# First attention: scores in both row halves, values in both column halves, and key chunks added ahead of the sums

## The chip, the cores and the metric
One core of a Trainium2 chip runs the kernel. The metric is the device time of one execution in microseconds, the median of several runs. The profile is of one execution.

## The reference
Two transformer blocks and a mixture of experts are computed in float32 on 528 tokens (16 meta tokens and 512 real ones, width 1024). The change touches only the attention of the first layer: 16 heads of 64, with stick-breaking weights.

```python
def stick_breaking_attention(q, k, v):
    """q, k, v: (B, H, T, Dh). Strictly causal stick-breaking weights:
    A[t,s] = sigmoid(z_ts) * prod_{s<j<t} (1 - sigmoid(z_tj)), z = q.k/sqrt(d)."""
...
        z = jnp.einsum('bhqd,bhkd->bhqk', qb.astype(jnp.float32), kf) * scale
        q_pos = q0 + jnp.arange(BLOCK_Q)
        past = key_pos[None, :] < q_pos[:, None]
        log_keep = jnp.where(past, jax.nn.log_sigmoid(-z), 0.0)
        after = lax.cumsum(log_keep, axis=3, reverse=True) - log_keep
        w = jnp.where(past, jnp.exp(jax.nn.log_sigmoid(z) + after), 0.0)
        return jnp.einsum('bhqk,bhkd->bhqd', w.astype(v.dtype), v)
```

So the logarithm of a weight is the score minus the sum of softplus of the scores over this key and all later ones.

## The kernel before
The instructions of each engine are written out by hand in the order in which the engine runs them; semaphores are the only order between engines. Activations lie transposed, features on the 128 partitions and tokens along the row.

The first attention takes the heads in eight pairs, `pair(i, s)`. A pair's queries (`A_q`), keys (`A_k`) and values (`A_v`) are one weight block of 128 features each: head 0 of the pair is on partitions 0 to 63, head 1 on 64 to 127. `qkv(i, s, j)` makes them by a `product` of 48 matmuls (eight chunks, three terms of a high and low split in rounded float32, two halves of 264 tokens) in `psG`; VectorE's `stage` scales them out. They are made a pair ahead: while a pair's heads are worked on, the next pair's three products stand between their steps, so that TensorE has work while other engines prepare its next input. `vt` turns the values by five transposes, and VectorE copies the result to `A_vt`.

For each head the keys are cut into five chunks (four of 128 and a tail of 16), and scores stand with keys on the partitions and queries along the row. The queries fall into three parts: 0 to 255 and the last 16 (the tail) belong to part 0 in bank 0 of `psA` (464 columns), 256 to 511 to part 1 in banks 1 and 2 (896 columns). The steps of a head are:

1. `scores` (L587): eleven calls in plain float32, queries against keys, on the 64 partitions of the head.
2. ScalarE's `exps` (L1324 to L1326): absolute value, exponential, logarithm, for part 0 and then part 1; VectorE's `softplus` (L1907) into `A_sp`; GpSimd masks the future out of it (L2692).
3. `sums` (L604, L621): matrices of minus ones, and a triangle of them, subtract the softplus sums from the scores where they lie. For later key chunks a source is read again and again with a broadcast.
4. ScalarE's `weights` (L1335): exponential into `A_w`; GpSimd masks it.
5. `values` (L630): eleven calls, weights against turned values, into the 64 partitions of the head in bank 3 of `psA`, the tail into bank 0.
6. VectorE's `outputs` (L1926, L1927) copies the result to `A_o`; this frees the banks (`a_free`) for the next head's `scores`. After a pair ScalarE and VectorE split it into a high and a low part (`O_hi`, `O_lo`) for the output projection.

Between these, ScalarE (`high`) and VectorE (`low`) split the weights that SyncE has loaded into two ring slots.

Of the kernel before, what the change touches and what calls it, by code (L numbers as in the profile page):

```python
# [33 lines left out]
P = 128  # L34
D = 1024
KC = D // P
# [61 lines left out]
def build(nc, a):  # L98
    top = ExitStack()

    def sb(name, shape, dt=F32, ctx=top):
        return ctx.enter_context(nc.sbuf_tensor(name, shape, dt))

    def sem(name):
# [42 lines left out]
    A_t = sb("A_t", [P, SP_A + SP_B], ctx=pa)  # L147
    A_sp = sb("A_sp", [P, SP_A + SP_B], ctx=pa)
    A_w = sb("A_w", [P, SP_A + SP_B], ctx=pa)
    pa.close()  # L150

    pb = ExitStack()
# [151 lines left out]
    act_own, dve_own, begun = sem("act_steps"), sem("dve_steps"), sem("steps_begun")  # L304
    n_sq, n_add, n_sum, n_r0, n_root, n_t, n_hi, n_lo = (
        sem(f"norm_{x}") for x in ("squares", "squares_added", "sums", "root", "root_refined", "scaled", "high", "low"))
    a_stage, a_vt, a_z, a_abs, a_sp, a_spm, a_cum, a_w, a_wm, a_o, a_free = (
        sem(f"stick_{x}") for x in ("staged", "vt", "scores", "softplus_log", "softplus", "masked", "summed",
                                    "weights", "weights_masked", "outputs", "free"))
    o_hi, o_lo = sem("attn_high"), sem("attn_low")  # L310
    m_r, m_t, m_hi, m_lo = (sem(f"mlp_{x}") for x in ("relu", "square", "high", "low"))
# [181 lines left out]
    def _(pe):  # L493
# [53 lines left out]

        def qkv(i, s, j, first=False):  # L550

            p = 2 * i + s
            if j != 1:
                pe.wait_ge(w_split[j // 2], use("a_qkv", p, 0) + 1)

            if j == 0 and not first:
                pe.wait_ge(a_stage, 3 * p)
            if j == 1 and not first:
                pe.wait_ge(a_vt, p)
            if j == 2:  # L560
                pe.wait_ge(a_stage, 3 * p + 1)
            product(j % 2, j // 2, (j % 2) * KC, xhi, xlo, T, ready=0 if first and j == 0 else None)

        def vt(i, s):

            par = 1

            pe.wait_ge(a_stage, 3 * (2 * i + s) + 3)
            for c in range(NT):
                w = P if c < 4 else TAIL  # L570
                mm = pe.transpose(psG[0:w, 2 * par + c // 4, (c % 4) * P:(c % 4) * P + P],
                                  A_v[:, c * P:c * P + w], ident)
            mm.then_inc(g_done, 1)

        def scores(i, s, hh, first=False):
            n = 4 * i + 2 * s + hh
            rows = slice(HD * hh, HD * hh + HD)
            q, k = A_q[rows, s, :], A_k[rows, s, :]

            if not first:  # L580
                pe.wait_ge(a_free, n)
            if hh == 0:
                pe.wait_ge(a_stage, 3 * (2 * i + s) + 3)
                pe.wait_ge(a_vt, 2 * i + s + 1)

            def z(bank, col, c, q0, q1, start=False):
                return pe.matmul(psA[:, bank, col:col + q1 - q0], k[:, c * P:c * P + P], q[:, q0:q1],  # L587
                                 start=start, stop=False, skip_group_check=True)
            z(0, 0, 0, 0, 256, True)
            z(0, 256, 1, 128, 256)  # L590
            for c in range(NT):
                mm = z(0, 384 + TAIL * c, c, 512, T)
            mm.then_inc(a_z, 1)
            z(1, 0, 0, 256, 512, True)
            z(1, 256, 1, 256, 512)
            z(2, 0, 2, 256, 512, True)
            z(2, 256, 3, 384, 512).then_inc(a_z, 1)

        def sums(i, s, hh):

            n = 4 * i + 2 * s + hh

            def take(bank, c0, c1, tri, src):
                return pe.matmul(psA[:, bank, c0:c1], tri, src, start=False, stop=False, skip_group_check=True)  # L604

            pe.wait_ge(a_spm, 2 * n + 1)
            take(0, 0, SP_A, neg_tri, A_sp[:, 0:SP_A])
            take(0, 128, 256, neg_ones, A_sp[:, 256:384])
            for c in range(1, NT):
                src = A_sp[:, 384 + TAIL * c:384 + TAIL * (c + 1)].rearrange("p (a n) -> p a n", a=1)  # L610
                mm = take(0, 384, 384 + TAIL * c, neg_ones, src.broadcast_to([P, c, TAIL]))
            mm.then_inc(a_cum, 1)
            pe.wait_ge(a_spm, 2 * n + 2)
            B = SP_A
            take(1, 0, 512, neg_tri, A_sp[:, B:B + 512])
            take(2, 0, 384, neg_tri, A_sp[:, B + 512:B + 896])
            take(1, 0, 256, neg_ones, A_sp[:, B + 256:B + 512])
            src = A_sp[:, B + 512:B + 768].rearrange("p (a n) -> p a n", a=1)
            take(1, 0, 512, neg_ones, src.broadcast_to([P, 2, 256]))
            src = A_sp[:, B + 768:B + 896].rearrange("p (a n) -> p a n", a=1)  # L620
            pe.matmul(psA[:, 1, :].rearrange("p (a n) -> p a n", a=2)[:, :, 128:256], neg_ones,  # L621
                      src.broadcast_to([P, 2, 128]), start=False, stop=False, skip_group_check=True)
            take(2, 128, 256, neg_ones, A_sp[:, B + 768:B + 896]).then_inc(a_cum, 1)

        def values(i, s, hh):
            n = 4 * i + 2 * s + hh
            rows = slice(HD * hh, HD * hh + HD)

            def pv(out, c, src, start=False, keys=P):
                return pe.matmul(out, A_vt[0:keys, s, c, rows], src[0:keys], start=start, stop=False,  # L630
                                 skip_group_check=True)
            o, B = psA[rows, 3, :], SP_A
            pe.wait_ge(a_wm, 2 * n + 1)
            pv(o[:, 0:256], 0, A_w[:, 0:256], True)
            pv(o[:, 128:256], 1, A_w[:, 256:384])
            for c in range(NT):
                keys = P if c < 4 else TAIL
                pv(psA[rows, 0, SP_A:SP_A + TAIL], c, A_w[:, 384 + TAIL * c:384 + TAIL * (c + 1)], keys=keys)
            pe.wait_ge(a_wm, 2 * n + 2)
            for c in range(3):  # L640
                pv(o[:, 256:512], c, A_w[:, B + 256 * c:B + 256 * c + 256])
            pv(o[:, 384:512], 3, A_w[:, B + 768:B + 896]).then_inc(a_o, 1)

        def pair(i, s, more=True, first=False):

            ni, ns = (i, 1) if s == 0 else (i + 1, 0)
            for hh in range(2):
                scores(i, s, hh, first=first and hh == 0)
                if more:
                    qkv(ni, ns, 2 * hh)  # L650
                sums(i, s, hh)
                if more and hh == 0:
                    qkv(ni, ns, 1)
                if more and hh == 1:
                    vt(ni, ns)
                values(i, s, hh)

        qkv(0, 0, 0, first=True)
        pe.wait_ge(s_late, 48)
        norm_sum((0, T))  # L660
        qkv(0, 0, 1, first=True)
        qkv(0, 0, 2, first=True)
        vt(0, 0)

        def both(i):
            pair(i, 0)
# [598 lines left out]
    def _(act):  # L1265
# [50 lines left out]
        def exps(n, u):  # L1316

            c0, c1 = (0, SP_A) if u == 0 else (SP_A, SP_A + SP_B)
            act.wait_ge(a_z, 2 * n + u + 1)
            if u == 0:  # L1320
                src = psA[:, 0, 0:SP_A]
            else:
# [495 lines left out]
    def _(dve):  # L1818
# [78 lines left out]
        add_square(KC - 1, (0, T))  # L1897
        low("a_qkv", 0, 1)
        norm_root((0, T))
        own.done(dve.memset(A_k[:, :, T:TP], 0.0))  # L1900


        def softplus(n, u):
# [3 lines left out]
            dve.scalar_tensor_tensor(out=A_sp[:, c0:c1], in0=src, scalar=0.0, in1=A_t[:, c0:c1],  # L1907
                                     op0=ALU.max, op1=ALU.add).then_inc(a_sp, 1)

        def stage(i, s, j):  # L1910

            dve.wait_ge(g_done, G0 + 8 * i + 4 * s + j + 1)
            dst, scale = ((A_q[:, s, :], HD ** -0.5), (A_k[:, s, 0:T], None), (A_v[:, :], None))[j]
            evicted(dst, place(j % 2)[:, :, 0:TH], (0, T), scale).then_inc(a_stage, 1)

        def vt(i, s):
            t = 8 * i + 4 * s + 3
# [4 lines left out]
        def outputs(i, s, hh):  # L1922
            n = 4 * i + 2 * s + hh
            rows = slice(HD * hh, HD * hh + HD)
            dve.wait_ge(a_o, n + 1)
            dve.tensor_copy(A_o[rows, s, 0:512], psA[rows, 3, :])  # L1926
            dve.tensor_copy(A_o[rows, s, 512:T], psA[rows, 0, SP_A:SP_A + TAIL]).then_inc(a_free, 1)  # L1927

        def outputs_low(p, s):
            dve.wait_ge(o_hi, p + 1)  # L1930
# [3 lines left out]
        def pair(i, s, more=True, nxt="a_qkv", first=False):  # L1934
# [2 lines left out]
            b = p + 2 if nxt == "a_qkv" else 0  # L1937
            for hh in range(2):
                n = 2 * p + hh
                softplus(n, 0)  # L1940
                softplus(n, 1)
                if hh == 0 and not first:
                    outputs_low(p - 1, 1 - s)
                if more:
                    stage(ni, ns, 2 * hh)
                    if hh == 0:
                        stage(ni, ns, 1)
                    else:
                        vt(ni, ns)
                outputs(i, s, hh)  # L1950
                if more:
                    low(nxt, b, hh)

        for j in range(3):
            stage(0, 0, j)
        vt(0, 0)
        low("a_qkv", 1, 0)
        low("a_qkv", 1, 1)

        def both(i):  # L1960
            pair(i, 0)
            pair(i, 1)
        pair(0, 0, first=True)
        pair(0, 1)
        repeat(dve, 1, 3, both)
        pair(3, 0, nxt="a_o")
        pair(3, 1, more=False)
        outputs_low(7, 1)
# [919 lines left out]
```

## Time and profile before

| what | us |
|---|---|
| median of 3 runs | 2917.64 (2915.21 to 2920.24) |
| profiled execution, own time | 2915.18 |
| its span | 2913.6 |
| TensorE busy in it | 2655.2 |
| VectorE, ScalarE, GpSimd busy | 1378.2, 919.4, 60.6 |
| first attention, first scores call to the output projection | 378.91 |

Times in the rows below are from the start of the span. A matmul's length holds the way through the array, so that lengths overlap; how fast matmuls follow each other is read from their starts. The granted clock is the share of 2.4 GHz that TensorE got.

### The profile page before, as it was taken

What the parts mean: (1) busy time and instruction counts of PE and PEld (TensorE: products, weight loads), DVE (VectorE), ACT (ScalarE), POOL (GpSimd) and SP (SyncE); (2) the same over time, 40 slices, a digit from 0 to 9 for tenths busy, and PEclk for the clock granted to TensorE, in tenths of its full rate; (3) what the DMA queues carried; (4) which work ended last, traced back from release to release, by engine and by line L of the source; (5) the groups of instructions that cost most, each with busy time, mean ns of one, the idle gap of its engine ahead of it and who ended that gap; (6) DMA issues with size and microseconds to landing.
All of it is one profiled execution on the core that took longest, in us unless ns stands there. A gap on an engine that the chain in (4) does not pass through costs nothing. (4 is left out here: it accounts for less than half of the span.)

```text
span 2913.6 us, 42376 instructions
## 1 busy us (share of the span) xinstructions
PE 2655.2 (91%) x17186; PEld 2096.3 (72%) x17186; DVE 1378.2 (47%) x2227; ACT 919.4 (32%) x1395; POOL 60.6 (2%) x168
## 2 busy tenths in 40 slices
PE   7999999999997898699999798999899889999993
PEld 6888879999985787478888576888778654544541
DVE  4222215555578676555555555788743431111112
ACT  3333323222233444332222343555443311111111
POOL 0101000000000000000000000000000000000001
PEclk9899979999998998699999898999899989999997
DMA  2110102222221101022222110111123469999994
GB/s 101 42 35 30 44 27 87 95 93 86 86 87 44 44 30 44 15 100 101 100 87 86 51 51 30 52 65 58 51 87 102 198 255 423 423 423 423 423 422 192
DMA packets 55974, 378.27 MB, mean 130 GB/s; under 512 B 6448, under 2 KB 6464, under 8 KB 13888
## 3 DMA queue, kind: packets, MB, share of 16 engines
q1 hardware_dynamic: 51552, 361.10, 32.2%
q0 software_dynamic: 4320, 15.73, 1.4%
q8 instruction: 74, 1.21, 0.2%
q14 instruction: 28, 0.23, 0.0%
HBM read 365.80 MB, written 11.01 MB: 129 GB/s over the span
## 5 line engine op out<-in xcount | busy, mean ns | idle before, releaser
L509 PE MATMUL psG<-xhi,whi 128*128 128x264 f32 (+1 forms) x1280 | 426.6, 333 | 2.3 <-POOLq L2687 1.3
L510 PE MATMUL psG<-xlo,whi 128*128 128x264 f32 (+1 forms) x1280 | 418.1, 327 | 0.0
L511 PE MATMUL psG<-xhi,wlo 128*128 128x264 f32 (+1 forms) x1280 | 416.7, 326 | 0.0
L1833 DVE TENSOR_TENSOR wlo<-raw,whi 128x2048 fp32r<-128x2048 f32 (+2 forms) x144 | 312.3, 2169 | 123.8 <-ACT whi L1282 123.3
L1282 ACT ACTIVATE whi<-raw 128x2048 fp32r<-128x2048 f32 (+2 forms) x144 | 260.9, 1812 | 314.0 <-PE psG L511 166.2
L509 PEld LDWEIGHTS psG<-xhi,whi 128*128 128x128 f32 x1280 | 249.5, 195 | 36.4 <-issue 9.4
L510 PEld LDWEIGHTS psG<-xlo,whi 128*128 128x128 f32 x1280 | 249.6, 195 | 18.5 <-issue 1.4
L511 PEld LDWEIGHTS psG<-xhi,wlo 128*128 128x128 f32 x1280 | 249.2, 195 | 17.9
L2642 DVE SCALAR_TENSOR_TENSOR E_s<-psA,E_l 128x512 f32<-128x512 f32 x17 | 11.8, 692 | 371.1 <-ACT E_l L1568 371.1
L1217 PE MATMUL psA<-E_rawF,E_xg 128*64 128x512 f32 x816 | 178.0, 592 | 0.8 <-DVE E_xg L2621 0.8
L510 PE MATMUL psA<-xlo,whi 128*128 128x264 f32 (+1 forms) x448 | 148.6, 332 | 0.0
L511 PE MATMUL psA<-xhi,wlo 128*128 128x264 f32 (+1 forms) x448 | 148.2, 331 | 0.0
L509 PE MATMUL psA<-xhi,whi 128*128 128x264 f32 (+1 forms) x448 | 148.2, 331 | 0.0
L1978 DVE TENSOR_TENSOR h<-h,psG 128x512 f32<-128x512 f32 (+1 forms) x152 | 102.3, 692 | 95.4 <-PE psG L511 93.8
L1217 PEld LDWEIGHTS psA<-E_rawF,E_xg 128*64 128x64 f32 x816 | 58.5, 137 | 116.9 <-issue 115.9
L1202 PEld LDWEIGHTS psG<-E_S,E_v 128*128 128x128 f32 x1088 | 124.9, 195 | 22.2 <-issue 22.2
L799 PE MATMUL psG<-xhi,whi 128*128 128x264 f32 (+1 forms) x400 | 127.2, 318 | 14.1 <-DVE C_hold L1889 10.3
L1202 PE MATMUL psG<-E_S,E_v 128*128 128x128 f32 x1088 | 128.1, 279 | 9.0 <-DVE E_S L2614 9.0
L1239 PE MATMUL psG<-E_rawB,E_hg 128*64 128x512 f32 x544 | 123.5, 607 | 11.7 <-ACT E_hg L1799 11.7
L1390 ACT ACTIVATE M_t<-M_r 128x528 f32<-128x528 f32 (+1 forms) x64 | 40.9, 639 | 294.2 <-DVE M_r L2006 294.2
L509 PE MATMUL psG<-M_hi,whi 128*128 128x264 f32 (+1 forms) x384 | 123.5, 322 | 0.0
L509 PE MATMUL psA<-M_hi,whi 128*128 128x264 f32 (+1 forms) x384 | 123.5, 322 | 0.0
(459 smaller groups left out, 5274.2 us busy)
## 6 DMA issues: line engine op xcount, KB each, us to landing
E_rawF<-in_w_moe SPq DMA_DIRECT2D x102, 1024.0 KB, 21.4
E_rawB<-in_w_moe SPq DMA_DIRECT2D x68, 1024.0 KB, 17.9
raw<-in_w_mlp SPq DMA_DIRECT2D x64, 1024.0 KB, 4.8
E_rawD<-in_w_moe SPq DMA_DIRECT2D x34, 1024.0 KB, 24.5
raw<-in_w_c_h SPq DMA_DIRECT2D x16, 1024.0 KB, 4.9
y_rows<-E_y POOLq DMA_DIRECT2D x17, 512.0 KB, 8.0
raw<-in_w_a_qkv SPq DMA_DIRECT2D x8, 1024.0 KB, 4.9
raw<-in_w_b_kv SPq DMA_DIRECT2D x8, 1024.0 KB, 4.8
```

What stands on the lines that cost most here:

```text
L509: pe.matmul(out, whi[:, wslot, wt], xh[:, k, lo:hi], start=(k == 0), stop=False)
L510: pe.matmul(out, whi[:, wslot, wt], xl[:, k, lo:hi], start=False, stop=False)
L511: mm = pe.matmul(out, wlo[:, wslot, wt], xh[:, k, lo:hi], start=False, stop=(k == ks - 1))
L799: pe.matmul(out, whi[:, wslot, wt], xhi[:, k, lo:hi], start=(k == 0), stop=False, skip_group_check=True)
L1202: mm = pe.matmul(psG[:, 2 + c // 4, (c % 4) * P:(c % 4 + 1) * P], E_v[:, t, c * P:(c + 1) * P], E_S[:, t, :], start=(c % 4 == 0 and t == 0 ...
L1217: mm = pe.matmul(psA[at, half, :], E_xg[:, k, at], raw_slot(p, j)[:, kk * D + half * EFF:kk * D + (half + 1) * EFF], start=(k == 0), stop= ...
L1239: mm = pe.matmul(psG[at, half, :], E_hg[:, k, at], raw_slot(p, j)[:, kk * D + half * 512:kk * D + (half + 1) * 512], start=(k == 0), stop= ...
L1282: act.activation(whi[:, s, 0:tiles * P], raw[:, s, 0:tiles * P], ACT.Copy).then_inc(w_high[s], 1)
L1390: act.activation(M_t[:, j, 0:tok], M_r[:, j, 0:tok], ACT.Square).then_inc(m_t, 1)
L1833: dve.tensor_tensor(wlo[:, s, 0:tiles * P], raw[:, s, 0:tiles * P], whi[:, s, 0:tiles * P].bitcast(F32), ALU.subtract).then_inc(w_split[s], 1)
L1978: dve.tensor_tensor(hm, hm, src, ALU.add).then_inc(r_add, 1)
L2642: dve.scalar_tensor_tensor(out=E_s[:, :], in0=psA[:, 0, :], scalar=0.0, in1=E_l[:, :], op0=ALU.min, op1=ALU.subtract).then_inc(e_min, 1)
```

## The change
- `scores`: calls into bank 0 use the head's own half of the partitions, calls into banks 1 and 2 the other half, from copies of the queries and keys with halves exchanged (`A_qs`, `A_ks`), which VectorE's new `swapped` makes. The calls of the two halves alternate. One signal at the end takes the place of two, and the wait on `a_free` becomes one on the masked weights of the heads before.
- `sums`: VectorE's new `later` adds the softplus values of later key chunks into `A_la` and `A_lb`, and one matrix of minus ones on each takes the place of the broadcast calls: seven calls for twelve.
- `values`: the outputs of queries 256 to 511 go to the other half of the partitions of bank 3, in alternation with the rest, and the tail into bank 3 too. All calls wait for both parts of the weights, and for the copies of the last head's outputs.
- Order: the values of a pair are turned behind the scores of its first head, not between the sums and the values of the second head of the pair before. The next pair's products (`qkv`, written out anew with the same matmuls) stay whole and where they were.

```diff
--- before.py
+++ after.py
@@ -147,6 +147,11 @@
...
+    A_qs = sb("A_qs", [P, 2, T], ctx=pa)
+    A_ks = sb("A_ks", [P, 2, TP], ctx=pa)
+    A_la = sb("A_la", [P, 4 * TAIL], ctx=pa)
+    A_lb = sb("A_lb", [P, SEQ], ctx=pa)
...
@@ -547,54 +552,67 @@
...
+        def vt(s):
             for c in range(NT):
                 w = P if c < 4 else TAIL
-                mm = pe.transpose(psG[0:w, 2 * par + c // 4, (c % 4) * P:(c % 4) * P + P],
-                                  A_v[:, c * P:c * P + w], ident)
+                mm = pe.transpose(psG[0:w, 2 + c // 4, (c % 4) * P:(c % 4) * P + P], A_v[:, c * P:c * P + w], ident)
             mm.then_inc(g_done, 1)
         def scores(i, s, hh, first=False):
-            n = 4 * i + 2 * s + hh
             rows = slice(HD * hh, HD * hh + HD)
-            q, k = A_q[rows, s, :], A_k[rows, s, :]
-            if not first:
-                pe.wait_ge(a_free, n)
+            other = slice(HD - HD * hh, 2 * HD - HD * hh)
             if hh == 0:
                 pe.wait_ge(a_stage, 3 * (2 * i + s) + 3)
-                pe.wait_ge(a_vt, 2 * i + s + 1)
+            if not first:
+                pe.wait_ge(a_wm, 2 * (4 * i + 2 * s + hh))
             def z(bank, col, c, q0, q1, start=False):
+                q, k = (A_q[rows, s, :], A_k[rows, s, :]) if bank == 0 else (A_qs[other, s, :], A_ks[other, s, :])
                 return pe.matmul(psA[:, bank, col:col + q1 - q0], k[:, c * P:c * P + P], q[:, q0:q1],
                                  start=start, stop=False, skip_group_check=True)
+            def tail(c):
+                return z(0, 384 + TAIL * c, c, 512, T)
             z(0, 0, 0, 0, 256, True)
+            z(1, 0, 0, 256, 512, True)
             z(0, 256, 1, 128, 256)
-            for c in range(NT):
-                mm = z(0, 384 + TAIL * c, c, 512, T)
-            mm.then_inc(a_z, 1)
-            z(1, 0, 0, 256, 512, True)
             z(1, 256, 1, 256, 512)
+            tail(0)
+            tail(1)
             z(2, 0, 2, 256, 512, True)
-            z(2, 256, 3, 384, 512).then_inc(a_z, 1)
+            tail(2)
+            tail(3)
+            z(2, 256, 3, 384, 512)
+            tail(4).then_inc(a_z, 1)
         def sums(i, s, hh):
@@ -606,61 +624,67 @@
             pe.wait_ge(a_spm, 2 * n + 1)
             take(0, 0, SP_A, neg_tri, A_sp[:, 0:SP_A])
             take(0, 128, 256, neg_ones, A_sp[:, 256:384])
-            for c in range(1, NT):
-                src = A_sp[:, 384 + TAIL * c:384 + TAIL * (c + 1)].rearrange("p (a n) -> p a n", a=1)
-                mm = take(0, 384, 384 + TAIL * c, neg_ones, src.broadcast_to([P, c, TAIL]))
-            mm.then_inc(a_cum, 1)
+            pe.wait_ge(a_late, 2 * n + 1)
+            take(0, 384, 384 + 4 * TAIL, neg_ones, A_la[:, :]).then_inc(a_cum, 1)
             pe.wait_ge(a_spm, 2 * n + 2)
             B = SP_A
             take(1, 0, 512, neg_tri, A_sp[:, B:B + 512])
             take(2, 0, 384, neg_tri, A_sp[:, B + 512:B + 896])
-            take(1, 0, 256, neg_ones, A_sp[:, B + 256:B + 512])
-            src = A_sp[:, B + 512:B + 768].rearrange("p (a n) -> p a n", a=1)
-            take(1, 0, 512, neg_ones, src.broadcast_to([P, 2, 256]))
-            src = A_sp[:, B + 768:B + 896].rearrange("p (a n) -> p a n", a=1)
-            pe.matmul(psA[:, 1, :].rearrange("p (a n) -> p a n", a=2)[:, :, 128:256], neg_ones,
-                      src.broadcast_to([P, 2, 128]), start=False, stop=False, skip_group_check=True)
-            take(2, 128, 256, neg_ones, A_sp[:, B + 768:B + 896]).then_inc(a_cum, 1)
+            take(2, 128, 256, neg_ones, A_sp[:, B + 768:B + 896])
+            pe.wait_ge(a_late, 2 * n + 2)
+            take(1, 0, 512, neg_ones, A_lb[:, :]).then_inc(a_cum, 1)
         def values(i, s, hh):
             n = 4 * i + 2 * s + hh
             rows = slice(HD * hh, HD * hh + HD)
+            own, other = psA[rows, 3, :], psA[HD - HD * hh:2 * HD - HD * hh, 3, :]
             def pv(out, c, src, start=False, keys=P):
                 return pe.matmul(out, A_vt[0:keys, s, c, rows], src[0:keys], start=start, stop=False,
                                  skip_group_check=True)
-            o, B = psA[rows, 3, :], SP_A
-            pe.wait_ge(a_wm, 2 * n + 1)
-            pv(o[:, 0:256], 0, A_w[:, 0:256], True)
-            pv(o[:, 128:256], 1, A_w[:, 256:384])
-            for c in range(NT):
-                keys = P if c < 4 else TAIL
-                pv(psA[rows, 0, SP_A:SP_A + TAIL], c, A_w[:, 384 + TAIL * c:384 + TAIL * (c + 1)], keys=keys)
+            def tail(c):
+                return pv(own[:, 256:256 + TAIL], c, A_w[:, 384 + TAIL * c:384 + TAIL * (c + 1)], keys=P if c < 4 else TAIL)
+            B = SP_A
+            if hh == 0:
+                pe.wait_ge(a_vt, 2 * i + s + 1)
+            pe.wait_ge(a_free, n)
             pe.wait_ge(a_wm, 2 * n + 2)
-            for c in range(3):
-                pv(o[:, 256:512], c, A_w[:, B + 256 * c:B + 256 * c + 256])
-            pv(o[:, 384:512], 3, A_w[:, B + 768:B + 896]).then_inc(a_o, 1)
+            pv(own[:, 0:256], 0, A_w[:, 0:256], True)
+            pv(other[:, 256:512], 0, A_w[:, B:B + 256], True)
+            pv(own[:, 128:256], 1, A_w[:, 256:384])
+            pv(other[:, 256:512], 1, A_w[:, B + 256:B + 512])
+            tail(0)
+            tail(1)
+            pv(other[:, 256:512], 2, A_w[:, B + 512:B + 768])
+            tail(2)
+            tail(3)
+            pv(other[:, 384:512], 3, A_w[:, B + 768:B + 896])
+            tail(4).then_inc(a_o, 1)
         def pair(i, s, more=True, first=False):
             ni, ns = (i, 1) if s == 0 else (i + 1, 0)
-            for hh in range(2):
-                scores(i, s, hh, first=first and hh == 0)
-                if more:
-                    qkv(ni, ns, 2 * hh)
-                sums(i, s, hh)
-                if more and hh == 0:
-                    qkv(ni, ns, 1)
-                if more and hh == 1:
-                    vt(ni, ns)
-                values(i, s, hh)
+            scores(i, s, 0, first=first)
+            vt(s)
+            if more:
+                qkv(ni, ns, 0)
+            sums(i, s, 0)
+            if more:
+                qkv(ni, ns, 1)
+            values(i, s, 0)
+            scores(i, s, 1)
+            if more:
+                qkv(ni, ns, 2)
+            sums(i, s, 1)
+            values(i, s, 1)
         qkv(0, 0, 0, first=True)
         pe.wait_ge(s_late, 48)
         norm_sum((0, T))
         qkv(0, 0, 1, first=True)
         qkv(0, 0, 2, first=True)
-        vt(0, 0)
         def both(i):
             pair(i, 0)
@@ -1316,7 +1340,7 @@
         def exps(n, u):
             c0, c1 = (0, SP_A) if u == 0 else (SP_A, SP_A + SP_B)
-            act.wait_ge(a_z, 2 * n + u + 1)
+            act.wait_ge(a_z, n + 1)
             if u == 0:
                 src = psA[:, 0, 0:SP_A]
             else:
@@ -1897,7 +1921,8 @@
         add_square(KC - 1, (0, T))
         low("a_qkv", 0, 1)
         norm_root((0, T))
-        own.done(dve.memset(A_k[:, :, T:TP], 0.0))
+        dve.memset(A_k[:, :, T:TP], 0.0)
+        dve.memset(A_ks[:, :, T:TP], 0.0)
         def softplus(n, u):
@@ -1907,11 +1932,35 @@
             dve.scalar_tensor_tensor(out=A_sp[:, c0:c1], in0=src, scalar=0.0, in1=A_t[:, c0:c1],
                                      op0=ALU.max, op1=ALU.add).then_inc(a_sp, 1)
+        def later(n, u):
+            dve.wait_ge(a_spm, 2 * n + u + 1)
+            if u == 0:
+                sp = A_sp[:, 384:SP_A]
+                dve.tensor_copy(A_la[:, 3 * TAIL:4 * TAIL], sp[:, 4 * TAIL:5 * TAIL])
+                own.done(dve.tensor_tensor(A_la[:, 0:3 * TAIL], sp[:, TAIL:4 * TAIL], sp[:, 2 * TAIL:5 * TAIL], ALU.add))
+                dve.tensor_tensor(A_la[:, 0:2 * TAIL], A_la[:, 0:2 * TAIL], A_la[:, 2 * TAIL:4 * TAIL], ALU.add)\
+                    .then_inc(a_late, 1)
+            else:
+                sp = A_sp[:, SP_A:SP_A + SP_B]
+                last = sp[:, 768:896]
+                dve.tensor_copy(A_lb[:, 256:384], sp[:, 512:640])
+                own.done(dve.tensor_tensor(A_lb[:, 0:256], sp[:, 256:512], sp[:, 512:768], ALU.add))
+                dve.tensor_tensor(A_lb[:, 384:512], sp[:, 640:768], last, ALU.add)
+                dve.tensor_tensor(A_lb[:, 128:256], A_lb[:, 128:256], last, ALU.add).then_inc(a_late, 1)
         def stage(i, s, j):
             dve.wait_ge(g_done, G0 + 8 * i + 4 * s + j + 1)
             dst, scale = ((A_q[:, s, :], HD ** -0.5), (A_k[:, s, 0:T], None), (A_v[:, :], None))[j]
             evicted(dst, place(j % 2)[:, :, 0:TH], (0, T), scale).then_inc(a_stage, 1)
+        def swapped(i, s, j):
+            dve.wait_ge(a_stage, 3 * (2 * i + s) + j + 1)
+            dst, src = ((A_qs[:, s, :], A_q[:, s, :]), (A_ks[:, s, 0:T], A_k[:, s, 0:T]))[j]
+            dve.tensor_copy(dst[0:HD], src[HD:P])
+            dve.tensor_copy(dst[HD:P], src[0:HD])
         def vt(i, s):
             t = 8 * i + 4 * s + 3
@@ -1922,9 +1971,11 @@
         def outputs(i, s, hh):
             n = 4 * i + 2 * s + hh
             rows = slice(HD * hh, HD * hh + HD)
+            other = slice(HD - HD * hh, 2 * HD - HD * hh)
             dve.wait_ge(a_o, n + 1)
-            dve.tensor_copy(A_o[rows, s, 0:512], psA[rows, 3, :])
-            dve.tensor_copy(A_o[rows, s, 512:T], psA[rows, 0, SP_A:SP_A + TAIL]).then_inc(a_free, 1)
+            dve.tensor_copy(A_o[rows, s, 0:256], psA[rows, 3, 0:256])
+            dve.tensor_copy(A_o[rows, s, 512:T], psA[rows, 3, 256:256 + TAIL])
+            dve.tensor_copy(A_o[rows, s, 256:512], psA[other, 3, 256:512]).then_inc(a_free, 1)
         def outputs_low(p, s):
             dve.wait_ge(o_hi, p + 1)
@@ -1937,32 +1988,43 @@
             b = p + 2 if nxt == "a_qkv" else 0
             for hh in range(2):
                 n = 2 * p + hh
+                if hh == 0:
+                    vt(i, s)
                 softplus(n, 0)
                 softplus(n, 1)
-                if hh == 0 and not first:
-                    outputs_low(p - 1, 1 - s)
-                if more:
-                    stage(ni, ns, 2 * hh)
-                    if hh == 0:
+                later(n, 0)
+                later(n, 1)
+                if hh == 0:
+                    if not first:
+                        outputs_low(p - 1, 1 - s)
+                    if more:
+                        stage(ni, ns, 0)
+                        swapped(ni, ns, 0)
                         stage(ni, ns, 1)
-                    else:
-                        vt(ni, ns)
+                        swapped(ni, ns, 1)
+                elif more:
+                    stage(ni, ns, 2)
                 outputs(i, s, hh)
                 if more:
                     low(nxt, b, hh)
         for j in range(3):
+            if j == 2:
+                swapped(0, 0, 0)
+                swapped(0, 0, 1)
             stage(0, 0, j)
-        vt(0, 0)
         low("a_qkv", 1, 0)
         low("a_qkv", 1, 1)
         def both(i):
+            own.body(i, 8)
             pair(i, 0)
             pair(i, 1)
         pair(0, 0, first=True)
         pair(0, 1)
+        own.base -= 8
         repeat(dve, 1, 3, both)
+        own.end(3)
         pair(3, 0, nxt="a_o")
         pair(3, 1, more=False)
         outputs_low(7, 1)
```

## Rows read from the trace of the kernel before

**Rows 1.** The page, first part: busy us (share of the span) and instructions.
```profile
PE 2655.2 (91%) x17186; PEld 2096.3 (72%) x17186; DVE 1378.2 (47%) x2227; ACT 919.4 (32%) x1395; POOL 60.6 (2%) x168
```

**Rows 2.** Stretches: length, busy time by engine, granted clock, DMA share, GB/s.
```profile
39.36:375.36 336.00, 323.50 (x1995) 275.85 (x1995) 85.75 (x113) 108.47 (x133) 32.65 (x112) 0.91 0.11 38
...
375.36:418.27 42.91, 37.17 (x136) 25.58 (x136) 8.61 (x11) 13.32 (x18) 5.96 (x18) 0.68 0.13 43
```

**Rows 3.** Timeline of TensorE, one pair's end: start, length, instructions, [idle before].
```profile
176.10 4.85 PE L604 MATMUL psA<-A_sp,con 128*128 128x464 f32 x20
180.79 0.59 PE L621 MATMUL psA<-A_sp,con 128*128 128x256 f32 x2
181.22 0.38 PE L604 MATMUL psA<-A_sp,con 128*128 128x128 f32 x2
181.44 0.71 PE L571 MATMUL psG<-con,A_v 128*128 128x128 f32 x5
182.08 3.16 PE L630 MATMUL psA<-A_w,A_vt 128*64 128x256 f32 x22
186.12 3.55 PE L587 MATMUL psA<-A_q,A_k 64*128 64x256 f32 x22 [0.88 <-DVE A_o L1927]
189.60 0.59 PE L509 MATMUL psG<-xhi,whi 128*128 128x264 f32 x1
```

**Rows 4.** Timeline of weight loads among short passes, of scores and of values.
```profile
165.80 1.30 PEld L587 LDWEIGHTS psA<-A_q,A_k 64*128 64x128 f32 x11
...
182.68 0.54 PEld L630 LDWEIGHTS psA<-A_w,A_vt 128*64 128x64 f32 x7
```

**Rows 5.** Timeline of TensorE, second attention's scores, the two row halves in turn.
```profile
1044.40 0.29 PE L845 MATMUL psA<-B_kl,B_qh 64*128 64x272 f32 x2
1044.52 0.29 PE L845 MATMUL psA<-B_kh,B_ql 64*128 64x272 f32 x2
```

**Rows 6.** Timeline of TensorE, the recurrence's chunk scores, four column quarters in turn.
```profile
1847.71 0.43 PE L1060 MATMUL psA<-R_x 128*32 128x32 f32 x28
```

**Rows 7.** Timeline from a head's last sums to its values, no product between.
```profile
391.50 0.38 PE L604 MATMUL psA<-A_sp,con 128*128 128x128 f32 x2
...
393.00 0.54 POOL L2692 TENSOR_SCALAR_AFFINE_SELECT A_w<-A_w 128x128 f32<-128x128 f32 x2 [7.07 <-ACT A_w L1335]
...
393.60 1.73 PE L630 MATMUL psA<-A_w,A_vt 128*64 128x256 f32 x8 [0.28 <-POOL A_w L2692]
```

**Rows 8.** Stretches of one scores call, what follows it, and a later product.
```profile
186.12:189.60 3.48, 3.48 (x23) 3.13 (x23) 1.20 (x1) 2.09 (x4) 0.00 (x0) 0.99 0.28 78
189.60:193.00 3.40, 3.40 (x16) 3.40 (x16) 0.94 (x2) 3.00 (x4) 0.56 (x2) 0.50 0.20 75
...
215.80:221.76 5.96, 5.96 (x49) 5.96 (x49) 1.73 (x2) 3.01 (x4) 1.10 (x4) 1.00 0.42 166
```

**Rows 9.** Groups by line and form, VectorE: busy us, mean ns | idle before.
```profile
L1926 DVE COPY A_o<-psA 64x512 f32<-64x512 f32 x16 | 11.0, 688 | 53.0 <-PE psA L630 53.0
...
L1927 DVE COPY A_o<-psA 64x16 f32<-64x16 f32 x16 | 2.6, 163 | 0.0
```

**Rows 10.** Timeline of a head without a product: from the scores to the sums.
```profile
378.55 0.59 ACT L1326 ACTIVATE A_t<-A_t 128x464 f32<-128x464 f32 x1
...
380.40 0.92 ACT L1324 ACTIVATE A_t<-psA 128x896 f32<-128x896 f32 x1 [1.27 <-PE psA L587]
...
383.32 1.09 DVE L1907 SCALAR_TENSOR_TENSOR A_sp<-psA,A_t 128x896 f32<-128x896 f32 x1 [3.50 <-ACT A_t L1326]
...
385.48 1.22 PE L604 MATMUL psA<-A_sp,con 128*128 128x512 f32 x1 [0.87 <-POOL A_sp L2692]
```

**Rows 11.** Timeline of TensorE where the first attention begins and where it ends.
```profile
37.53 0.77 PE L571 MATMUL psG<-con,A_v 128*128 128x128 f32 x5 [0.80 <-DVE A_v L1888]
39.36 0.75 PE L587 MATMUL psA<-A_q,A_k 64*128 64x256 f32 x1 [1.06 <-DVE A_vt L1920]
...
418.27 0.59 PE L509 MATMUL psG<-O_hi,whi 128*128 128x264 f32 x1 [2.29 <-DVE O_lo L1932]
```

More of the change, by code:

```diff
@@ L306, in build @@
         sem(f"norm_{x}") for x in ("squares", "squares_added", "sums", "root", "root_refined", "scaled", "high", "low"))
-    a_stage, a_vt, a_z, a_abs, a_sp, a_spm, a_cum, a_w, a_wm, a_o, a_free = (
-        sem(f"stick_{x}") for x in ("staged", "vt", "scores", "softplus_log", "softplus", "masked", "summed",
+    a_stage, a_vt, a_z, a_abs, a_sp, a_spm, a_late, a_cum, a_w, a_wm, a_o, a_free = (
+        sem(f"stick_{x}") for x in ("staged", "vt", "scores", "softplus_log", "softplus", "masked", "later_added", "summed",
                                     "weights", "weights_masked", "outputs", "free"))
@@ L546, in norm_sum, with qkv @@
             mm.then_inc(n_sum, 1)
-        def qkv(i, s, j, first=False):
+        def qkv(i, s, j, parts=(0, 1), first=False):
             p = 2 * i + s
[L553 to L562, printed above, removed]
@@ L564, in vt @@
-        def vt(i, s):
-            par = 1
-            pe.wait_ge(a_stage, 3 * (2 * i + s) + 3)
+            if 0 in parts:
+                if j != 1:
+                    pe.wait_ge(w_split[j // 2], use("a_qkv", p, 0) + 1)
+                if j == 0 and not first:
+                    pe.wait_ge(a_stage, 3 * p)
+                if j == 1 and not first:
+                    pe.wait_ge(a_vt, p)
+                if j == 2:
+                    pe.wait_ge(a_stage, 3 * p + 1)
+            if first and j == 0:
+                product_by_chunks(0, 0, 0, xhi, xlo, T, ready=0)
+                return
@@ new lines, in qkv @@
+            for b in parts:
+                lo = b * TH
+                for k in range(KC):
+                    wt = slice(((j % 2) * KC + k) * P, ((j % 2) * KC + k + 1) * P)
+                    out = place(j % 2)[:, b, 0:TH]
+                    pe.matmul(out, whi[:, j // 2, wt], xhi[:, k, lo:lo + TH], start=(k == 0), stop=False)
+                    pe.matmul(out, whi[:, j // 2, wt], xlo[:, k, lo:lo + TH], start=False, stop=False)
+                    mm = pe.matmul(out, wlo[:, j // 2, wt], xhi[:, k, lo:lo + TH], start=False, stop=(k == KC - 1))
@@ L569, in vt @@
+            if 1 in parts:
+                mm.then_inc(g_done, 1)
+        def vt(s):
             for c in range(NT):
                 w = P if c < 4 else TAIL
-                mm = pe.transpose(psG[0:w, 2 * par + c // 4, (c % 4) * P:(c % 4) * P + P],
-                                  A_v[:, c * P:c * P + w], ident)
+                mm = pe.transpose(psG[0:w, 2 + c // 4, (c % 4) * P:(c % 4) * P + P], A_v[:, c * P:c * P + w], ident)
             mm.then_inc(g_done, 1)
         def scores(i, s, hh, first=False):
-            n = 4 * i + 2 * s + hh
@@ L1954, in _ @@
         for j in range(3):
+            if j == 2:
+                swapped(0, 0, 0)
+                swapped(0, 0, 1)
             stage(0, 0, j)
-        vt(0, 0)
         low("a_qkv", 1, 0)
```

## Prediction

> **What bounds the kernel now.** I read the page first: TensorE is busy for nine tenths of the span and every other engine for at most half [rows 1]. Then I cut the first attention into stretches by the first scores call of each pair of heads: seven pairs that carry the next pair's products take 336.00 us, 48.0 each, and the eighth, which carries none, 42.91 [rows 2]. In the seven TensorE has no idle time of note except one kind. The timeline of one pair shows it [rows 3]: sums 5.34 us (176.10 to 181.44), turning of the values 0.64, values calls and the wait behind them 4.04, scores 3.48, then a product. The scores call stands 0.88 us because it waits for the copies of the outputs. So here a microsecond taken from TensorE's own stream is a microsecond of the span, and the stages behind hang on its end. In the eighth pair the chain of waits through ScalarE, VectorE and GpSimd decides. All estimates below are made against the profiled execution (2915.18 us); the median of the runs shown, 2917.64, is 2.5 above it.
>
> **What a call costs.** Each float32 call leaves two matmuls (11 scores calls, 22 matmuls). Two of 256 columns take 0.43 us (180.79 to 181.22), so a pass streams 0.84 ns a column [rows 3]. A short pass costs its weight load instead: eleven loads of 128 columns in 1.30 us, one lasting 0.19, are 0.111 apart, and seven of 64 columns in 0.54, one lasting 0.19, 0.058 apart [rows 4]. A check: the old sums stream 2800 columns twice, 4.70 us, and its eight short passes add 0.62 to their streams: 5.32 against 5.34 measured.
>
> **Sums.** Twelve calls become seven: columns 464, 128, 64, 512, 384, 128, 512, together 2192, twice 3.68 us, with 0.12 for the short pass and 0.06 for waits 3.85. Saved 1.5 a head.
>
> **Scores.** The calls stay 11, but those of bank 0 use one half of the rows and those of banks 1 and 2 the other. The nearest row is in the second attention, whose scores alternate the halves: pairs of 272 columns start 0.12 us apart (1044.40, 1044.52), the time of one such stream for two matmuls [rows 5]. Those are rounded operands with one pass a call; here a call's two passes stay on one half. So I walk the new order with three rules: passes start in issue order, a half streams one pass at a time, a short pass costs 0.111 in its half. The first two calls give 0.43 for bank 0 and 0.65 for bank 1, the third and fourth end at 0.65 and 1.08, two tails hold the other half until 1.20, the fifth call ends at 1.63, two more tails reach 1.75, the last half-width call ends at 1.97. With 0.1 at either end 2.2 instead of 3.48: saved 1.3 a head. Bounds: no overlap, nothing saved; halves quite free of each other, the bank 0 half alone, 0.65 + 1.11 + 0.1 = 1.85, saved 1.6.
>
> The issue order is what limits this. The Trainium skill says in "TensorE: Matmul & The Clock Gate" (Part 3, The mechanism) that matmuls start and end strictly in program order even where tiles run side by side; the starts in this trace are in that order. By that rule the scores are 2.2, without it 1.85, 5.6 us less over 16 heads.
>
> **Values.** The same with column halves, inside one bank. The nearest row is the recurrence's chunk scores, which go round four quarters of the columns: 28 passes of 32 columns in 0.43 us, one lasting 0.20, start 9 ns apart where one stream is 27 [rows 6]. I take overlap as given. The walk: 0.91 after the first four calls, 1.13 after two tails, the 256-column call to 1.56, two tails between, the last half-width call to 1.78, the 16-key tail to 2.0, and 0.2 until the next stage starts: 2.2. Without overlap it is 3.1.
>
> **The output wait.** The scores no longer wait for the copies: bank 0 holds no outputs any more, and what they now wait for is passed on TensorE already. The old 4.04 with its wait becomes 2.2: saved 1.84 a head. The copies (now three) move out of the path; the new wait on them, ahead of the values, is a whole head later.
>
> **The new hole.** In each second head the turning of the values is moved away from between sums and values (it now follows the first head's scores, at the same 0.64), and the values wait for both parts of the weights. From the end of the sums (391.50 + 0.38) to the values' start (393.60) are 1.72 us: an exponential of ScalarE, a mask of GpSimd (0.54 from 393.00) and their hand-overs [rows 7]. So far the turning and the calls on the first part covered this. Now nothing does, and the last pass is 512 columns, whose drain adds 0.16: 1.9 a pair. In first heads a product of 5.96 [rows 8] still covers it.
>
> **Work that should stay hidden.** VectorE gets four copies of 64x528 a pair, the small additions, and one more output copy. A 64x512 copy takes 0.688 and a 64x16 copy 0.163 [rows 9], so an instruction costs 0.15 and 1.06 ns a column; the additions take 0.6 for the first part and 1.3 for the second. VectorE is busy 85.75 of 336 [rows 2], so the room is there; what matters is the order. From the end of the scores ScalarE needs some 1.85 for the first part, three functions of at most 0.59 and their gaps; the second part's functions, VectorE's softplus and the masks take 380.40 to 385.48 [rows 10]. So the second part is masked 6.95 after the scores (1.87 + 5.08), the first additions are done at 6.5 (VectorE's softplus ends at 5.9), the second at 8.3. TensorE comes to the sums after a product, at 5.85, needs the first additions at 6.85 and the second at 8.8. That hides both, by 0.3 and 0.5 us. Behind those waiting instructions stand the weights, so every tenth beyond the cover is a tenth a head. The swapped copies wait for a product and end before the next pair needs them: free; with no cover 2.8 a pair. ScalarE now starts after all scores instead of after their first part; since the whole is to last 2.2 and the first part alone lasted about 1.9 (384 columns twice, ten short passes, 0.1), that costs 0.3 at most, in the eighth pair alone.
>
> **Start and end.** The first scores start after the staging (37.53) instead of after turning and two copies (39.36) [rows 11]: 1.8 saved. In the eighth pair a head goes: scores 2.3, first functions to 4.2, chain to 9.25, second sums 1536 columns twice, 2.6 at 2.4 GHz and 5.2 at 1.2, the granted share there being 0.68 [rows 2], the 1.72, values 2.2: 18.4 at the lower clock. Two of these and the hand-over behind the last (2.29 [rows 11]) are 39.1 against 42.91: I take 4 saved; at 2.4 GHz it would be 9.
>
> **The clock.** Over the seven pairs the granted share is 0.91 [rows 2]; 9% of 336 is 29 us that a full clock would give back. It falls to half behind scores: 0.99 while the scores run, 0.50 in the next 3.4 us, under a product [rows 8]. Those scores used half of the rows for 3.48 us after standing 0.88. The change makes them short and removes the wait, but puts 1.9 us of idleness into every second head. I take 10 back; bounds 20 lost and 29 won.
>
> **Sum.** Per pair 2 x (1.5 + 1.3 + 1.84) - 1.9 = 7.4; seven pairs 51; with 1.8, 4 and 10 it is 67. 2915.2 - 67 = 2848 on the profile's scale, 2850 on that of the runs.
>
> **Rivals.**
> A. Float32 passes of two halves don't overlap. For it: no row shows row halves with two passes a call. Against: the loads and starts of the second attention lie on one another. Scores alone lose 21 us: 2871. With the values too, 2886.
> B. The hole costs more than it seems and the kernel gets slower: TensorE cools in it, and values, scores, turning and product run at 1.2 GHz. A pair has 35.0 us of work at full clock (products 3 x 5.96, sums 2 x 3.85, scores and values 4 x 2.2, turning 0.64) and the hole; 48.8, the old mean plus a seventh of what start and end save, is reached at a granted share of 0.75, and below it the kernel is slower. At the eighth pair's 0.68, which has such holes and no product, a pair takes 53.4 and the time is 2917.6 + 7 x 5.4 - 5.8, some 2950. Against: seven tenths of each pair remain product and sums, and a product not behind the fall runs at 1.00 [rows 8].
> C. VectorE's additions come late: with 0.15 more on each of its seven small instructions the sums stand about 0.5 in each second head (the first heads have the turning as more cover), 4 us, and no clock comes back either: 2864.
> D. The clock comes back nearly whole: 2832.
>
> **Chances.** Forecast 2838 to 2862: 0.50. C, or no clock gained (2862 to 2872): 0.14. A (2870 to 2890): 0.12. D (2825 to 2838): 0.17. B: 0.03. Within 0.2% (6 us, about what this measurement can tell): 0.02. Beyond these 0.02. For 8 in 10 I take 2832 to 2880. Faster 0.95, same 0.02, slower 0.03.
>
> **What would show it.** The scores' 22 matmuls in about 2.2 us and the values' in 2.0; sums at 3.9 without idle time from VectorE; scores right behind the values; some 1.9 us idle ahead of the values in second heads, released by GpSimd; pairs of about 39 us; a granted share above 0.93. I am wrong if the starts of the two halves keep a whole stream between them, if the additions release the sums, or if the share falls below 0.8.

## The result and the profile after

The changed kernel takes 2820.88 us (median of 4 runs, 2820.08 to 2822.10) against 2918.29 for the kernel before in the same series: a ratio of 0.9668, 95% interval 0.9651 to 0.9684. That is 97 us less, where 67 were forecast, and 11 us below the range. The profiled execution's span is 2819.0, 94.6 shorter, and all of it went in the first attention. The two stretches that answer to [rows 2], in the same columns:

```profile
37.62:285.56 247.94, 235.31 (x1855) 202.82 (x1855) 119.18 (x249) 108.08 (x133) 31.00 (x112) 1.00 0.15 52
285.56:323.37 37.81, 23.49 (x123) 14.42 (x121) 13.60 (x32) 13.12 (x18) 6.00 (x18) 0.77 0.15 51
```

Seven pairs went from 336.00 to 247.94 (88.1 less), the eighth from 42.91 to 37.81 (5.1 less), and the first scores start at 37.62 instead of 39.36 (1.7 less): 94.9 together. The granted clock of the seven pairs is 1.00 instead of 0.91.

A second head's end on TensorE, answering to [rows 3] (start, length, instructions, idle before):

```profile
100.84 1.16 PE L622 MATMUL psA<-A_sp,con 128*128 128x464 f32 x4
101.84 0.33 PE L622 MATMUL psA<-A_la,con 128*128 128x64 f32 x2
102.01 1.94 PE L622 MATMUL psA<-A_sp,con 128*128 128x512 f32 x6
103.79 1.02 PE L622 MATMUL psA<-A_lb,con 128*128 128x512 f32 x2
106.62 1.95 PE L644 MATMUL psA<-A_w,A_vt 128*64 128x256 f32 x22 [1.80 <-POOL A_w L2754]
108.50 0.48 PE L600 MATMUL psA<-A_q,A_k 64*128 64x256 f32 x1
108.50 0.48 PE L600 MATMUL psA<-A_qs,A_ks 64*128 64x256 f32 x1
108.82 0.38 PE L600 MATMUL psA<-A_q,A_k 64*128 64x256 f32 x1
108.82 0.38 PE L600 MATMUL psA<-A_qs,A_ks 64*128 64x256 f32 x1
...
110.37 0.76 PE L585 MATMUL psG<-con,A_v 128*128 128x128 f32 x5
```

The sums run from 100.84 to 104.82 without idle time. Then TensorE stands 1.80 us for GpSimd's mask of the weights: the new hole, as forecast. The values take 1.88 (106.62 to 108.50) and the scores follow them at once and take 1.87 (108.50 to 110.37); before it was 4.04 and 3.48. The first passes of the two row halves start together at 108.50, and the second pass of the own half, which was issued between them, at 108.82: the halves do not keep the issue order between them.

The additions in the same head, on VectorE:

```profile
100.62 0.17 DVE L1940 COPY A_la<-A_sp 128x16 f32<-128x16 f32 x1
...
100.93 0.27 DVE L1942 TENSOR_TENSOR A_la<-A_la 128x32 f32<-128x32 f32 x1
101.44 0.23 DVE L1947 COPY A_lb<-A_sp 128x128 f32<-128x128 f32 x1 [0.24 <-POOL A_sp L2754]
...
102.25 0.28 DVE L1950 TENSOR_TENSOR A_lb<-A_lb,A_sp 128x128 f32<-128x128 f32 x1
```

They end at 101.20 and 102.53; TensorE uses them at 101.84 and 103.79. Both are covered, by 0.6 and 1.3 us.

### The profile page after: what moved, and what is told of

Read it like the earlier page. It is cut to its first block and busy times, and to the rows that moved or that the text cites. A ratio compares the mean times of both kernels' runs of the same rounds, so it can differ in the third digit from the quotient of the medians.

```text
span 2819.0 us, 42249 instructions
## 1 busy us (share of the span) xinstructions
PE 2554.4 (91%) x17026; PEld 2015.4 (71%) x17026; DVE 1417.4 (50%) x2388; ACT 918.8 (33%) x1395; POOL 59.0 (2%) x168
## 5 line engine op out<-in xcount | busy, mean ns | idle before, releaser
L514 PE MATMUL psG<-xhi,whi 128*128 128x264 f32 (+1 forms) x912 | 311.9, 342 | 2.2 <-POOLq L2749 1.3
L515 PE MATMUL psG<-xlo,whi 128*128 128x264 f32 (+1 forms) x912 | 307.1, 337 | 0.0
L516 PE MATMUL psG<-xhi,wlo 128*128 128x264 f32 (+1 forms) x912 | 306.1, 336 | 0.0
L514 PEld LDWEIGHTS psG<-xhi,whi 128*128 128x128 f32 x912 | 172.9, 190 | 32.9 <-issue 6.8
L515 PEld LDWEIGHTS psG<-xlo,whi 128*128 128x128 f32 x912 | 172.8, 190 | 18.4 <-issue 1.4
L516 PEld LDWEIGHTS psG<-xhi,wlo 128*128 128x128 f32 x912 | 173.2, 190 | 17.6
L823 PE MATMUL psG<-xhi,whi 128*128 128x264 f32 (+1 forms) x400 | 127.4, 319 | 14.0 <-DVE C_hold L1913 10.3
```

Source lines behind the costliest of these rows:

```text
L514: pe.matmul(out, whi[:, wslot, wt], xh[:, k, lo:hi], start=(k == 0), stop=False)
L515: pe.matmul(out, whi[:, wslot, wt], xl[:, k, lo:hi], start=False, stop=False)
L516: mm = pe.matmul(out, wlo[:, wslot, wt], xh[:, k, lo:hi], start=False, stop=(k == ks - 1))
L823: pe.matmul(out, whi[:, wslot, wt], xhi[:, k, lo:hi], start=(k == 0), stop=False, skip_group_check=True)
```

## The experiments

All edits below are on the changed kernel. Two theories stood for the clock, the largest part of the surplus: that scores on half of the rows let it fall, or that the idle time ahead of them did.

**Scores on one row half.**
```diff
-q, k = (A_q[rows, s, :], A_k[rows, s, :]) if bank == 0 else (A_qs[other, s, :], A_ks[other, s, :])
+q, k = (A_q[rows, s, :], A_k[rows, s, :])
```


> The changed kernel with all scores calls on the head's own half of the rows again; the rest, the missing wait on the output copies too, stays. The scores should take about 3.5 us instead of 1.87, 26 us over 16 heads: 2847 if the clock stays full. Theory (half-empty rows let the clock fall): the granted share of the seven pairs goes from 1.00 to 0.95 or less and the time to 2855 to 2872. Rival (the idle time ahead of the scores let it fall): the share stays at 1.00, 2847.

Measured 2858.15. The seven pairs:
```profile
37.87:314.83 276.96, 264.32 (x1855) 229.02 (x1855) 119.61 (x249) 108.04 (x133) 30.79 (x112) 0.97 0.13 46
```
The clock falls, but only to 0.97, between the two expectations. So the halves are worth 37 us by themselves; 24 of these are the length of the scores (3.39 against 1.87 in 16 heads). Where it falls, no wait need stand ahead: at 142.72 it fell near the end of scores that had followed the values at once, after 26 us without idle time on TensorE, and the product behind them had a share of 0.78:
```profile
142.84:150.29 7.45, 7.45 (x50) 7.45 (x50) 3.07 (x9) 4.45 (x6) 1.10 (x4) 0.78 0.39 141
```

**The wait on the output copies restored.**
```diff
 pe.wait_ge(a_wm, 2 * (4 * i + 2 * s + hh))
+pe.wait_ge(a_free, 4 * i + 2 * s + hh)
```


> The changed kernel with the scores waiting for the copies of the last head's outputs again, nothing else. The wait should put about 1.1 us ahead of each scores call but the first, 17 us: 2838 if the clock stays full. Theory (half-empty rows let the clock fall): share 1.00, 2838. Rival (the idle time let it fall): share 0.95 or less, 2848 to 2865.

Measured 2842.16, by the same window:
```profile
37.70:303.77 266.07, 237.65 (x1855) 205.10 (x1856) 120.47 (x253) 108.22 (x134) 31.03 (x112) 0.99 0.14 48
```
The values and the wait behind them take 3.08 instead of 1.88, counted from the start of the values to the start of the next scores. The wait alone hardly moves the clock: it falls once in the seven pairs, behind the scores at 172.19, where the next product takes 7.48 us instead of some 5.95.

**Both together.** The edits of the two runs above.

> Both together: scores on one half of the rows and the wait on the output copies, as before the change; sums and values as changed. 26 and 17 us by themselves: 2864. Both theories have the clock fall here, share about 0.91 and 2880 to 2890. If it stays at 1.00, the cause lies in neither, but in the sums or values.

Measured 2896.97:
```profile
38.06:353.31 315.25, 286.84 (x1856) 249.80 (x1856) 120.63 (x253) 108.08 (x134) 30.79 (x112) 0.90 0.12 41
```
Now the share is 0.90, about that of before the change (0.91). The two edits alone cost 37 and 21, together 76: some 18 us belong to their meeting. Neither theory as I had put it was enough, and the sums and values, changed in all these runs, are not what brought the clock back.

**Full rows at the same length.** Is it the rows, or just a stretch of slow matmuls behind a wait?
```diff
-q, k = (A_q[rows, s, :], A_k[rows, s, :]) if bank == 0 else (A_qs[other, s, :], A_ks[other, s, :])
+q, k = (A_qs, A_ks)[hh][:, s, :], A_k[:, s, :]
...
-    dst, src = ((A_qs[:, s, :], A_q[:, s, :]), (A_ks[:, s, 0:T], A_k[:, s, 0:T]))[j]
-    dve.tensor_copy(dst[0:HD], src[HD:P])
-    dve.tensor_copy(dst[HD:P], src[0:HD])
+    if j == 0:
+        dve.tensor_copy(A_qs[0:HD, s, :], A_q[0:HD, s, :])
+        dve.tensor_copy(A_ks[HD:P, s, 0:T], A_q[HD:P, s, :])
```
The other halves of these two tiles are set to zero once at the start, and the wait on the copies is restored.

> The changed kernel with the output wait restored and scores in one piece, as in the run with both (2897.0, share 0.90), but each call now reads all 128 rows: the keys of both heads against queries whose other head's half is zero. Same passes, same length (about 3.4 us), same wait; only the rows are full. Theory (scores on half of the rows, behind the idle wait, let the clock fall): share back to 0.98 or more and about 2868. Rival (a slow stretch of that length behind a wait does it, however many rows it fills): share 0.92 or less and 2890 or more.

Measured 2867.81, and the seven pairs:
```profile
39.92:324.50 284.58, 255.96 (x1855) 220.95 (x1856) 114.26 (x239) 108.10 (x134) 31.12 (x112) 1.00 0.13 45
```
Scores of 3.28 us behind the same wait (1.12 to 1.19), and the granted clock stays at 2.4 GHz through all seven pairs. So it is the rows: with half of them used (3.36 us where the clock is full) the clock falls again and again behind that wait, with all of them, half of the queries' rows zeros, it does not. For a share as low as the old 0.91 both the idle time and the half-empty rows were needed.

**The scores' halves in blocks.**
```diff
+z(1, 0, 0, 256, 512, True)
+z(1, 256, 1, 256, 512)
+z(2, 0, 2, 256, 512, True)
+z(2, 256, 3, 384, 512)
 z(0, 0, 0, 0, 256, True)
-z(1, 0, 0, 256, 512, True)
 z(0, 256, 1, 128, 256)
-z(1, 256, 1, 256, 512)
...
```
(the five tails follow)

> The changed kernel with the scores calls not in alternation: first the four of banks 1 and 2 (other half), then the seven of bank 0 (own half). If passes start in issue order, as my walk had it, the second block starts when the first is nearly over, the scores take about 3.3 us and the time is some 2844. If the halves run free of each other, the scores stay at 1.9 to 2.0 us and the time within 3 us of 2821.

Measured 2838.74, between the two. One scores step on TensorE:
```profile
133.54 1.34 PE L600 MATMUL psA<-A_qs,A_ks 64*128 64x256 f32 x5
134.52 0.48 PE L600 MATMUL psA<-A_q,A_k 64*128 64x256 f32 x1
134.73 0.38 PE L600 MATMUL psA<-A_qs,A_ks 64*128 64x256 f32 x1
134.84 0.38 PE L600 MATMUL psA<-A_q,A_k 64*128 64x256 f32 x1
134.94 0.38 PE L600 MATMUL psA<-A_qs,A_ks 64*128 64x128 f32 x2
135.05 1.40 PE L600 MATMUL psA<-A_q,A_k 64*128 64x128 f32 x12
```
The other half's eight passes were issued first. The own half's first pass starts at 134.52, when the fifth of them does: it overtakes three. Its second comes 0.32 later, though by issue order both belonged behind 135.05. So halves pass each other, but not without limit: the block order takes 2.84 us a step, the alternating one 1.87. Both expectations missed; the truth lies between, and alternation is worth 18 us.

**The old sums, no additions.**
```diff
-    later(n, 0)
-    later(n, 1)
```
and the twelve broadcast calls of the kernel before in `sums`.

> The changed kernel with the twelve broadcast calls of the old sums and without VectorE's additions. By the price of a column the sums cost 1.5 us more a head, 24 over 16, less 0.3 in eight second heads whose last pass is short again: 2842 if this term was sized rightly and the additions hold up nothing. Were the additions late, part of that would be given back: under 2838. The clock should stay at 1.00, as the sums fill all rows.

Measured 2840.99, as expected to 1 us, with the share of the seven pairs at 1.00: the term was sized rightly, and the additions hold up nothing.

**Values in one column half.**
```diff
-own, other = psA[rows, 3, :], psA[HD - HD * hh:2 * HD - HD * hh, 3, :]
+own = other = psA[rows, 3, :]
```
with the tail in bank 0, two output copies and the wait on them, as before the change.

> To be read against the run with the output wait restored (2842.2): the same with the values all in the head's own column half and the tail in bank 0, as before. If column halves pass each other as row halves do, the values lose about 1.2 us a head, the two copies for three give back 0.1: 18 us, 2860, with the share near 0.99. If half-empty columns let the clock fall as half-empty rows do, the share drops to 0.95 or less and the time is 2870 or more.

Measured 2858.81 (two runs, 2854.14 and 2863.47). The seven pairs:
```profile
37.91:315.51 277.60, 251.56 (x1855) 212.89 (x1856) 118.16 (x239) 108.21 (x134) 31.08 (x112) 1.00 0.13 46
```
Values and wait take 4.00 instead of 3.08. The values alone take 3.03 instead of 1.95 (with the way through the array), near the 1.2 us expected, and the wait is 0.17 shorter with two copies for three; so the two column halves overlap for the most part. Values on half of the columns do not lower the clock: it is 1.00 with the wait there. The two runs lie 9 us apart, so the size is read from the steps and not from their times.

**The hole filled.**
```diff
     if more:
-        qkv(ni, ns, 1)
+        qkv(ni, ns, 1, (0,))
     values(i, s, 0)
     scores(i, s, 1)
     if more:
-        qkv(ni, ns, 2)
+        qkv(ni, ns, 1, (1,))
+        qkv(ni, ns, 2, (0,))
     sums(i, s, 1)
+    if more:
+        qkv(ni, ns, 2, (1,))
     values(i, s, 1)
```
ScalarE's first `high` moves between the second head's `exps` and `weights`, and VectorE's staging of the keys, their exchanged copy and the first `low` move ahead of the staging of the values in the second head.

> The changed kernel with the second and third product of a pair cut in two 264-token halves: half of the second behind the first head's sums, its rest and half of the third behind the second head's scores, the last half between the second head's sums and values. Theory (the 1.8 us idle ahead of the second head's values are on the path and nothing else hides behind them): some 1.8 us a pair, 12.6 over seven, are gained: 2808. Rival (ScalarE's and VectorE's weight splitting, now crowded into the second head, takes the place of the wait): 2821 or more.

Measured 2807.89 (2806.79 to 2809.20, four runs), a ratio of 0.9621 to the kernel before (0.9603 to 0.9639): 13 us less than the changed kernel, as the hole alone would give. The seven pairs have no idle time on TensorE left (length, then its busy time):
```profile
37.41:272.45 235.04, 235.04 (x1855) 203.42 (x1855) 119.78 (x249) 107.92 (x133) 35.95 (x112) 1.00 0.15 52
```

## Why the prediction was wrong

The direction came true, and the sum was 28 us short on the profile's scale (67 against 94.9): two of its terms were too small. By its steps:

- **The clock** is the step that failed: I took 10 us back of at most 29. A pair of before at full clock, from the shortest length of each step, is 44.2 us (products 17.9, sums 10.6, scores 2 x 3.48, values with their wait 8.06, turning 0.64); seven are 309.3 of the 336.00 measured, so the half clock cost 26.7, and all of that came back. Short by 17. I feared that the new hole would hold the clock down as the old wait had seemed to. It does not: with a hole of 1.80 us in every second head the share is 1.00. The price should have been tied to the half-empty rows that the change removes: behind the same wait the share is 0.90 with half of the rows and 1.00 with all of them; half rows without the wait give 0.97, the wait with both halves in turn 0.99. The trace of before held a hint: each of the ten falls in the seven pairs came while scores ran or within half a microsecond behind them ([rows 8] shows one), none out of sums or values.
- **Scores and values**: the walk's first rule, that passes start in issue order, was wrong. It gave 2.2 for each; measured are 1.87 and 1.88. For the scores that is the bound that I had worked out for free halves (1.85). For the values I had worked out none; there too the first passes of the two halves start together, at 106.62, and 0.24 us ahead of the second pass of the call issued first. Over seven pairs 8.8 us. The Trainium skill's rule that I had weighed ("TensorE: Matmul & The Clock Gate", Part 3, The mechanism: matmuls start and end strictly in program order) does not hold for starts across row halves here: in the block run a pass started ahead of three that were issued earlier. The measurement decides.
- **Sums** 1.5 a head: right (a first head's sums and the product behind them 11.27 to 9.75; the run with the old sums 20 us slower, 22 expected).
- **The hole** 1.9 a pair: right; 1.80 idle, and 13 us gained where it was filled.
- **VectorE's work stays hidden**: right, and in the head shown with more cover (0.6 and 1.3 us) than the 0.3 and 0.5 forecast.
- **Start** 1.8: right (1.7). **Eighth pair** 4: it was 5.1, at a granted share of 0.77 instead of 0.68. Turning became 0.1 shorter between scores and product, 0.8 in all.
- **Rivals**: A is out, both kinds of halves overlap. B is out: the share is 1.00. C is out. D, the clock whole, is what happened, together with free halves, which I had as a bound for the scores but not as a case. The two bounds together, 19 us more for the clock and 5.6 for free halves in the scores, give 2825; the values, without such a bound, were 0.32 a head shorter than forecast, 5 us over 16, and the rest is small. The range ended at 2832 because each bound was taken alone.

What stays open: why half-empty rows and idle time together bring the clock down where neither does alone by as much, and how many issued passes a half can look past; the runs show three, in one order. Half-empty rows are also not the only way to a lower clock: in the eighth pair of the changed kernel, where both halves are filled but TensorE stands for 14.3 of 37.81 us, the share is 0.77.

## What to carry to other kernels

Price a change that fills empty rows of the array twice: for the shorter stream, and for the clock of whatever stands behind it. When two halves of the array work side by side, take the longer half's own stream as a first estimate: 1.85 for the scores, which took 1.87. For the values the same working would have given some 1.7 (an estimate: 896 columns twice at 0.84 ns, and 0.2 until the next stage), and they took 1.88. Issue the calls in alternation: in blocks the scores took 2.84. A stretch whose cover was moved away is worth refilling with a part of a product: 13 us here for cutting two products in halves.

## What the runs showed of the hardware that was not expected

- Plain float32 passes on two row halves do not keep the issue order between them: in alternation a step of 22 passes takes 1.87 us, what the own half alone would take (1.85). They are not free without limit: in block order it was 2.84.
- Scores of about 3.3 us behind some 1.1 us of idle time: on half of the rows the granted share of the seven pairs was 0.90, on all rows, half of them zeros, 1.00. With values on half of the columns, and the wait, it was 1.00.
